# The last token tile of the output stage cut in three column pieces, in a hybrid decoder layer on eight cores

## The diff under test

The first 16 tiles of the output stage stay as they are. Tile 16 is treated as follows:

- PE makes it in three column pieces, of 512, 256 and 256 columns (TAIL), each with 22 matmuls and a bank of its own: 66 matmuls instead of 44.
- DVE adds each piece to the residual, and right behind it multiplies the piece by `G3B` into `YO`, so the weight product stands ahead of the root. Behind the second piece it also adds the two partial sums of squares that are there by then, scales the sum by 1/1024 and adds epsilon.
- ACT squares each piece with an accumulated sum of its own (in the new small tile `PSS`). The root takes the third piece's sum as input and the first two pieces' share as bias.
- Behind the reciprocal, DVE scales columns 0 to 511 of `YO` in place and ACT columns 512 to 1023.
- SP stores the first half of the columns, ACT the second, each with 2 KB a row, and each waits for its own store at the end.

```diff
+TAIL = ((0, 512), (512, 768), (768, 1024))
...
-            for t in range(NTILE):
+            for t in range(NTILE - 1):
                 down(t)
+            t = NTILE - 1
+            for i, (lo, hi) in enumerate(TAIL):
+                b = next(eight)
+                for w in BK.turn(b, ("dn", t, i), Y1V, (t, i)):
+                    e.wait_ge(*w)
+                for f in range(NF):
+                    mm = e.matmul(PSUM[:, b, 0:hi - lo], lhsT=ACT_[f][:, t * 128:(t + 1) * 128],
+                                  rhs=WD[f][:, lo:hi], start=(f == 0), stop=(f == NF - 1))
+                mm.then_inc(DN.sem, DN.up((t, i)))
...
-            for t in range(NTILE):
+            for t in range(NTILE - 1):
                 e.wait_ge(*Y1V((t, 1)))
                 sq(2, t, X1R[t % 4][:, :], JNK[:, :])
                 rt(2, t, 1)
+            t = NTILE - 1
+            for i, (lo, hi) in enumerate(TAIL):
+                e.wait_ge(*Y1V((t, i)))
+                e.activation(out=JNK[:, lo:hi], in_=X1R[t % 4][:, lo:hi], func=AF.Square,
+                             accum_out=PSS[:, i:i + 1]).then_inc(SQ.sem, SQ.up((2, t, i)))
+            e.wait_ge(*SQ((2, t, 2)))
+            e.wait_ge(*Y1V("rest"))
+            e.activation(out=PSS[:, 4:5], in_=PSS[:, 2:3], func=AF.Sqrt, scale=1.0 / D, bias=PSS[:, 3:4]).then_inc(
+                RT.sem, RT.up((2, t)))
+            e.wait_ge(*RCP((2, t)))
+            e.wait_ge(*YOV(("g", t)))
+            e.activation(out=YO[t % 3][:, 512:], in_=YO[t % 3][:, 512:], func=AF.Copy, scale=PSS[:, 5:6]).then_inc(
+                YOA.sem, YOA.up(t))
+            e.wait_ge(*YOA(t))
+            e.dma_start(out=y_o[t * 128:(t + 1) * 128, 512:], in_=YO[t % 3][:, 512:]).then_inc(STY2.sem, STY2.up(t, 16))
+            e.wait_ge(*STY2(t))
...
+            for i, (lo, hi) in enumerate(TAIL):
+                b = BK.of["dn", t, i]
+                e.wait_ge(*DN((t, i)))
+                e.tensor_tensor(out=x[:, lo:hi], in0=PSUM[:, b, 0:hi - lo], in1=x[:, lo:hi], op=ADD).then_inc(
+                    Y1V.sem, Y1V.up((t, i)))
+                e.wait_ge(*Y1V((t, i)))
+                e.tensor_tensor(out=y[:, lo:hi], in0=x[:, lo:hi], in1=G3B[:, lo:hi], op=MUL).then_inc(
+                    YOV.sem, YOV.up(("g", t) if i == 2 else ("g", t, i)))
+                if i == 1:
+                    e.wait_ge(*SQ((2, t, 1)))
+                    e.tensor_tensor(out=PSS[:, 3:4], in0=PSS[:, 0:1], in1=PSS[:, 1:2], op=ADD).then_inc(
+                        Y1V.sem, Y1V.up("sum"))
+                    e.wait_ge(*Y1V("sum"))
+                    e.tensor_scalar(out=PSS[:, 3:4], in0=PSS[:, 3:4], scalar1=1.0 / D, scalar2=EPS, op0=MUL,
+                                    op1=ADD).then_inc(Y1V.sem, Y1V.up("rest"))
+            e.wait_ge(*RT((2, t)))
+            e.reciprocal(out=PSS[:, 5:6], in_=PSS[:, 4:5]).then_inc(RCP.sem, RCP.up((2, t)))
+            e.wait_ge(*RCP((2, t)))
+            e.wait_ge(*YOV(("g", t)))
+            e.tensor_scalar(out=y[:, 0:512], in0=y[:, 0:512], scalar1=PSS[:, 5:6], scalar2=None, op0=MUL).then_inc(
+                YOV.sem, YOV.up(t))
...
-                e.dma_start(out=y_o[t * 128:(t + 1) * 128, :], in_=YO[t % 3][:, :]).then_inc(
+                cs = slice(0, 512) if t == NTILE - 1 else slice(0, D)
+                e.dma_start(out=y_o[t * 128:(t + 1) * 128, cs], in_=YO[t % 3][:, cs]).then_inc(
```

More of the change, by code:

```diff
@@ L180, in program @@
         L9I = mt("L9I", [128, 16, 9])
+        PSS = mt("PSS", [128, 8])
         RR = mt("RR", [128, 16])
@@ L208, in program @@
         STO = sig("sto")
+        STY2, YOA = sig("stya"), sig("yoa")
         TR, PJ, BTP, KTM, EP, ES, YP, GL, WO, GU, DN = (
@@ L1114, in vector @@
                                        op0=MUL, op1=MUL).then_inc(YOV.sem, YOV.up(t))
+            t = NTILE - 1
+            x, y = X1R[t % 4], YO[t % 3]
+            e.wait_ge(*LDX1[t % 4](t))
+            e.wait_ge(*STY[t % 3](t - 3))
+            for i, (lo, hi) in enumerate(TAIL):
[19 more added lines that the diff above has]
+                YOV.sem, YOV.up(t))
         def gpsimd(e):
```

## The program it belongs to

```python
def rms_norm(x, g):
    xf = x.astype(jnp.float32)
    y = xf * lax.rsqrt(jnp.mean(xf * xf, axis=-1, keepdims=True) + EPS)
    return (y * g.astype(jnp.float32)).astype(x.dtype)
...
    hn = rms_norm(x, norm_ffn)
    x = x + (jax.nn.silu(hn @ w_gate) * (hn @ w_up)) @ w_down
...
    y_prompt = rms_norm(xp, norm_final)
    y_sample = rms_norm(xs, norm_final)
```

## Baseline

| quantity | value |
|---|---|
| time, median of three runs | 809.97 us |
| the three runs | 808.40, 809.97 and 853.06 us |
| span of the profiled execution, slowest core | 806.1 us |
| spans of its eight cores | 800.7 to 806.1 us |
| PE busy | 752.6 us, 93% |
| DVE busy | 373.4 us, 46% |
| ACT busy | 256.2 us, 32% |
| PE's share of the chain that ended last | 88% |

### One profiled run, no edit

How to read it: one execution, slowest core, us unless ns; L and a number is a source line. 1 busy time by engine, 2 the same in 40 slices (tenths; PEclk the granted TensorE clock), 3 DMA queues, 4 the chain that set the end, 5 groups by cost and what they waited for, 6 DMA issues and landing times.

```text
span 806.1 us, 13070 instructions; the slowest of 8 cores (800.7 to 806.1 us)
## 1 busy us (share of the span) xinstructions
PE 752.6 (93%) x4853; PEld 393.5 (49%) x4876; DVE 373.4 (46%) x543; ACT 256.2 (32%) x488; POOL 63.0 (8%) x97
## 2 busy tenths in 40 slices
PE   1678899999799999999999999999999999999996
PEld 0345555555354555555555555555555444444442
DVE  3779899999935887112222212222221122323332
ACT  6686473454145555111111111111111121111111
POOL 3004060002000001010100100101000000000000
PEclk9998999999799999999999999999999999999999
DMA  8930204115345886242242332422420233333221
GB/s 209 309 83 7 48 4 65 17 24 83 78 106 225 277 244 165 49 76 43 41 78 39 55 64 40 71 48 40 79 40 1 105 105 104 105 105 105 104 99 60
DMA packets 24397, 72.51 MB, mean 90 GB/s; under 512 B 2832, under 2 KB 3856, under 8 KB 24336
## 3 DMA queue, kind: packets, MB, share of 16 engines
q0 software_dynamic: 10368, 24.12, 18.1%
q1 hardware_dynamic: 13680, 47.34, 17.5%
q10 hardware_dynamic: 288, 0.21, 0.1%
HBM read 77.60 MB, written 18.17 MB: 119 GB/s over the span
## 4 chain that ended last, share of the span: by engine, by line
PE 88%; DVE 4%; issue 3%; DMA 2%; ACT 2%; SPq 1%; DVEq 0%; ACTq 0%
PE PSUM L421 40%; PE PSUM L435 20%; PE PSUM L290 13%; PE PSUM L406 7%; DMA XR<-x 2%; PE PSUM L377 2%; PE PSUM L395 2%; PE PSUM L270 1%; PE PSUM L382 1%; PE PSUM L312 1%; DVE S L888 1%; ACT XT L506 1%; ACT JNK L489 1%; PE PSUM L345 1%; DVE XN L801 0%
## 5 line engine op out<-in xcount | busy, mean ns | idle before, releaser
L421 PE MATMUL PSUM<-XT,WGU 128*128 128x436 bf16 (+1 forms) x1760 | 324.0, 347 | 0.0
L421 PEld LDWEIGHTS PSUM<-XT,WGU 128*128 128x128 bf16 x1760 | 171.9, 98 | 151.0
L936 DVE TENSOR_TENSOR ACT<-PSUM,SIL 128x436 bf16<-128x436 f32 (+1 forms) x110 | 67.2, 611 | 252.5 <-PE PSUM L421 252.0
L435 PE MATMUL PSUM<-WD,ACT 128*128 128x512 bf16 x733 | 160.7, 379 | 2.0 <-DVE ACT L936 1.2
L740 ACT ACTIVATE SIL<-PSUM 128x436 f32<-128x436 f32 (+1 forms) x110 | 58.7, 534 | 258.8 <-PE PSUM L421 258.8
L290 PE MATMUL PSUM<-XT,WIN 128*128 128x436 bf16 (+1 forms) x640 | 125.0, 356 | 4.8 <-DVE XT L815 2.7
L435 PEld LDWEIGHTS PSUM<-WD,ACT 128*128 128x128 bf16 x748 | 73.1, 98 | 89.4 <-issue 1.4
L290 PEld LDWEIGHTS PSUM<-XT,WIN 128*128 128x128 bf16 x640 | 62.8, 100 | 62.8 <-issue 12.8
L1108 DVE TENSOR_TENSOR X1R<-PSUM,X1R 128x512 f32<-128x512 f32 x34 | 23.5, 691 | 84.5 <-PE PSUM L435 84.5
L489 ACT ACTIVATE JNK<-X1R 128x1024 bf16<-128x1024 f32 x17 | 18.0, 1057 | 138.4 <-DVE X1R L1108 138.4
L406 PE MATMUL PSUM<-WOUT,MIX 128*128 128x512 bf16 x264 | 60.4, 379 | 0.4
(11 more groups left out here) (132 smaller groups left out, 522.3 us busy)
## 6 DMA issues: line engine op xcount, KB each, us to landing
WGU<-wgu POOLq DMA_DIRECT2D x22, 512.0 KB, 5.1
XR<-x SPq DMA_DIRECT2D x17, 512.0 KB, 17.0
X<-x SPq DMA_DIRECT2D x17, 512.0 KB, 5.9
x_s<-X SPq DMA_DIRECT2D x17, 512.0 KB, 3.5
X1R<-x_s SPq DMA_DIRECT2D x17, 512.0 KB, 4.1
y<-YO SPq DMA_DIRECT2D x17, 512.0 KB, 2.9
WD<-wd POOLq DMA_DIRECT2D x22, 256.0 KB, 5.9
WIN<-win POOLq DMA_DIRECT2D x16, 256.0 KB, 4.5
```

The costliest lines, as they stand in the source:

```text
L421: mm = e.matmul(PSUM[:, b, 0:hi - lo], lhsT=WGU[f % 3][:, gi, k, :], rhs=XT[:, k, lo:hi], start=(k == 0), stop=(k == 7))
L435: mm = e.matmul(PSUM[:, b, :], lhsT=ACT_[f][:, t * 128:(t + 1) * 128], rhs=WD[f][:, half * 512:(half + 1) * 512], start=(f == 0), stop=(f ...
L936: e.tensor_tensor(out=ACT_[f][:, lo:hi], in0=PSUM[:, b, 0:hi - lo], in1=SIL[(5 * f + q) % 2][:, 0:hi - lo], op=MUL).then_inc(ACV.sem, ACV. ...
```

## A guess before measuring

PE was taken to bound the kernel, leaving only the 7.2 us behind its last matmul to shorten. Saving 1.76 there and paying 0.09 on PE gives -1.7, from 809.2 to 807.5 us; range 805.3 to 811.0.

## Timing with the edit

The changed kernel takes 807.51 us in the median of 22 runs, the kernel before 809.52 us in as many. That is 1.9 us less, between 1.1 and 2.6 us. By the bound of 2% the two are the same; by the interval the change is a small gain.

The account below looks back on a forecast made before the run.

Parts of the forecast that it names:

- rival 1: Last stores: both share one path and land like one 512 KB store, so the gain is 1.3 us; chance 0.25.
- PE: Last tile's matmuls: 44 narrow ones at 0.110 us replace 22 wide ones at 0.216, costing +0.09 us.
- Cover for pieces one and two: DVE and ACT finish the earlier pieces during the last piece's 2.4 us of matmuls, with 0.8 us spare.
- Addition, Square, root, reciprocal: Last piece: 256-column addition saves 0.28 us, Square 0.65; root and reciprocal unchanged, a second wait before the root adds 0.07.
- Product ahead of the root: DVE's last weight product, 0.42 us, costs nothing while Square and root keep the result away over 1.0 us.
- Last scaling: Last tile: ACT's half 0.71 us, DVE's 0.45 to 0.64, against the present 1.28; saves 0.57 us.
- Issue of the last store: ACT issues its store 2.77 us behind PE's end, against 4.20 before: -1.43 us.
- Landing of the last store: ACT's 256 KB store lands 2.27 us after issue, 5.04 behind PE's end against 6.80: 1.76 us saved in all.
- From landing to the end: From last landing to span end: some 0.4 us before the change; no saving was counted here.
- rival 2: Last store: ACT's queue lands it slowly, after 5.3 us, making the kernel 1.4 us slower; chance 0.06.
- rival 3: Last tile's narrow matmuls don't hide their weight load: 9.1 us instead of 4.75, 2.5 us slower; chance 0.04.
- rival 4: ACT reloads a table between root and scaling, 1.283 us, leaving a gain of 0.4 us; chance 0.03.

Follow-up runs that it names:

- e7: Changed kernel with the last tile's pieces at 512, 384 and 128 columns instead of 512, 256, 256: tail after PE's last matmul 5.91 us, against 5.60.
- e2: Changed kernel with the last tile's two stores made one of 512 KB, issued by ACT: tail 5.84 us, against 5.60.
- e3: Changed kernel with the last tile's two stores made one of 512 KB, issued by SP: tail 5.76 us, against 5.60.
- e4: Changed kernel with both 256 KB stores of the last tile issued by SP, one behind the other: tail 5.64 us, against 5.60.
- e11: Changed kernel with pieces 512, 384, 128, DVE's last addition moved earlier, and SP's store also waiting for ACT's scaling: tail 5.57 us.
- e8: Changed kernel with pieces 512, 384, 128, DVE's last addition moved earlier, scaling and stores cut at column 704: tail 5.60 us, ratio to before 0.9974.
- e10: As e8, but one 512 KB store by SP once both parts are scaled: tail 5.49 us, against 5.60.

## Review

### Why the prediction was right

It forecast 807.5 us and a gain of 1.7 us; measured are 807.51 us and a gain of 1.9 (1.1 to 2.6). That the absolute number fits to the hundredth is luck: the comparable runs alone have a median of 807.34, and the two runs on which the forecast was built happened to have a mean of 809.2 where the eighteen give 809.15. The interval of the gain holds the forecast and rival 1 (1.3 us) alike, so the time doesn't decide between them; the traces do. One number of the forecast missed outright, the profiled span of 804.4 us: it was 807.4, since a core's span hangs on when its gate and up matmuls begin. And a ratio known to within 0.1% shows that far less than the 2% named there can be told from no change. The steps:

- **PE.** 0.110 us a narrow matmul forecast, 0.109 measured; the edit costs 0.06 us (480.35 - 480.29) instead of 0.09. The spacings from the Trainium skill that the prediction quoted would have made it 1.4 us; the trace, with 109 ns at 256 columns, doesn't show them.
- **Cover for pieces one and two.** 0.8 us of spare time forecast, 0.85 measured. e7 shows what happens without it.
- **Addition, Square, root, reciprocal.** 0.42, 0.51, 0.30 and 0.17 forecast; 0.43, 0.52, 0.30 and 0.17 measured. The second wait ahead of the root costs 0.05 us instead of 0.07.
- **Product ahead of the root.** Hidden, as forecast (it ends at 802.91, the root's result comes at 803.43).
- **Last scaling.** 0.71 on ACT forecast, 0.72 measured; 0.45 on DVE forecast, 0.49 measured, ahead of ACT's either way. No table load.
- **Issue of the last store.** 2.77 us behind PE's end forecast, 2.79 measured.
- **Landing of the last store: the step that missed.** The forecast took 2.27 us, the price of a 256 KB store alone, and measured are 2.51. The stores share the way (e2 to e4, e11), and the last lands 2.72 us after the first issue whichever queue it is on. This is rival 1, whose mechanism is right. Its value for the landing, 2.67 from ACT's issue, was too high, as the 512 KB count from SP's issue 0.21 us earlier; so the last landing comes at 5.30 us behind PE's end, between the forecast's 5.04 and rival 1's 5.44.
- **From landing to the end.** 0.30 us instead of 0.34 before, which gave back a little of that miss. The forecast had put nothing there.

Together the tail shrank by 1.60 us where 1.76 was forecast: 1.44 to the issue (1.43 forecast), 0.13 in the landing (0.33 forecast) and 0.04 behind it (each rounded). With PE's price the net gain is 1.55 us instead of 1.67, which is what the stretch from the gate and up matmuls on shows. The forecast's sum came nearer to it than rival 1's 1.3 although the rival had the landing's mechanism. SP's head start is missing in the rival's sum, and three small terms (PE's price, the path before the change, the end behind the landing) came out better than either had them, by 0.03 to 0.07 us each. Rivals 2 (a slow queue on ACT), 3 (weight loads not hidden) and 4 (a table load) are refuted by e2, by the spacing of 0.109 us, and by the chain.

### What to carry to other kernels

When everything after the last matmul stands in one row, count that row: it is the most an edit there can give, here 7.2 of 806 us, and narrower last pieces help only as long as the piece before them is dealt with under their matmuls. Ask first whether the cheaper kind of instruction alone does it, before a second engine is brought in. Two stores issued close together cost about what one store of their sum costs from the first issue on (2.72 us against 2.63 to 2.69), so the one that is ready early should go early. A split balanced so that both go at once gives nothing more: e8 has the earliest last issue of all, and its tail is longer than that of e10 with one store (5.60 against 5.49 us).

### What the runs showed of the hardware that was not expected

- A store of 256 KB lands 2.0 us after its issue when another of the same size follows 0.2 us behind, and the follower takes 2.5; issued together they take 2.5 and 2.7 (e11).
- The second store's packets hardly start before the first one's are out: 1.23 to 1.30 us after the issue, against 0.81 to 0.86 when the store is alone (e2).
- Two stores of 352 and 160 KB with rows of 2816 and 1280 bytes, issued within 0.05 us, took 2.7 and 2.9 us, 0.2 more than the even pair, 0.15 of it behind the last data packet.
- DVE scales 1024 float32 columns by a factor from a tile in 0.75 us, as fast as ACT scales 512 (0.72).
